# Another row order for the adaLN matrix, and its vectors loaded straight into columns

**Trace summary.** The page is one execution under the profiler, slowest core; times in us unless marked ns, Lnnn a source line. Parts: engine busy times, 40 slices in busy tenths (PEclk is TensorE's granted clock), DMA queues, the critical chain, the costliest instruction groups (busy, mean ns, idle before and its releaser), DMA issues.

```text
span 889.5 us, 6314 instructions; the slowest of 8 cores (884.9 to 889.5 us)
## 1 busy us (share of the span) xinstructions
PE 666.9 (75%) x2729; PEld 250.4 (28%) x2729; DVE 216.7 (24%) x231; ACT 102.4 (12%) x161; POOL 35.2 (4%) x37
## 2 busy tenths in 40 slices
PE   0567569999999668877796977777876776667765
PEld 0132114434466212234242422222322222122111
DVE  0011104556877767244033100000000001000001
ACT  0633008001000111231031000001000001000000
POOL 4000001100800000000000000000000000000000
PEclk9776868999988858999988898999999799998999
DMA  9999999999999999999999999999999999999995
GB/s 275 324 346 344 349 335 328 342 340 326 340 344 345 327 342 341 321 345 337 340 337 338 339 344 348 339 346 343 345 344 347 335 342 346 346 345 340 307 343 199
DMA packets 35164, 297.14 MB, mean 334 GB/s; under 512 B 3948, under 2 KB 4664, under 8 KB 10048
## 3 DMA queue, kind: packets, MB, share of 16 engines
q1 hardware_dynamic: 34128, 296.27, 97.8%
q10 hardware_dynamic: 496, 0.43, 0.2%
q0 software_dynamic: 512, 0.05, 0.1%
HBM read 296.20 MB, written 0.52 MB: 334 GB/s over the span
## 4 chain that ended last, share of the span: by engine, by line
DMA 80%; PE 12%; DVE 5%; SPq 1%; ACT 1%; issue 1%; another core or an unknown queue 0%; DVEq 0%; ACTq 0%
DMA stage<-in_w_ada 20%; DMA broad<-in_w_up 16%; DMA broad<-in_w_gate 8%; DMA stage<-in_w_in 8%; DMA wide<-in_w_ada 6%; DMA stage<-in_w_down 6%; DMA broad<-in_w_down 6%; DMA broad<-in_w_out 6%; PE PS L1459 5%; DMA xtok<-in_ctx 5%; PE PS L1149 3%; DVE acc L878 2%; PE PS L1171 1%; DVE acc_first L878 1%; SPq L540 1%; PE PS L1280 1%
## 5 line engine op out<-in xcount | busy, mean ns | idle before, releaser
L1459 PE MATMUL PS<-broad,h 128*64 128x512 f32 x704 | 192.5, 660 | 61.3 <-DMA broad<-in_w_up 35.7
L1219 PE MATMUL PS<-stage,xT 128*128 128x512 f32 x320 | 145.3, 614 | 1.7 <-ACT rawB L629 1.7
L1459 PEld LDWEIGHTS PS<-broad,h 128*64 128x64 f32 x704 | 59.8, 149 | 191.0 <-issue 95.8
L1219 PEld LDWEIGHTS PS<-stage,xT 128*128 128x128 f32 x320 | 62.4, 197 | 82.3 <-issue 78.7
L878 DVE SCALAR_TENSOR_TENSOR acc<-stage,sil,acc 128x2048 f32<-128x2048 f32 x30 | 70.8, 2361 | 37.7 <-DMA stage<-in_w_ada 37.5
L1171 PE MATMUL PS<-wide,silp 128*32 128x512 f32 x256 | 47.2, 875 | 40.7 <-DMA wide<-in_w_ada 39.8
L1108 DVE COPY both<-PS 128x512 f32<-128x512 f32 (+1 forms) x6 | 3.8, 682 | 256.1 <-PE PS L1459 256.1
L1149 PE MATMUL PS<-broad,hid 128*64 128x512 f32 x192 | 48.7, 656 | 20.7 <-DMA broad<-in_w_down 19.2
L1149 PE MATMUL PS<-stage,hid 128*64 128x512 f32 x144 | 34.6, 603 | 17.4 <-DMA stage<-in_w_down 17.4
L1257 PE MATMUL PS<-stage,own 128*32 128x512 f32 (+1 forms) x256 | 30.7, 597 | 13.9 <-DMA stage<-in_w_in 13.7
L878 DVE SCALAR_TENSOR_TENSOR acc_first<-stage,sil,acc_first 128x2048 f32<-128x2048 f32 x15 | 36.7, 2447 | 10.8 <-DMA stage<-in_w_ada 10.6
(11 more groups left out here) (196 smaller groups left out, 386.3 us busy)
## 6 DMA issues: line engine op xcount, KB each, us to landing
stage<-in_w_ada SPq DMA_DIRECT2D x64, 1024.0 KB, 19.4
wide<-in_w_ada SPq DMA_DIRECT2D x16, 2048.0 KB, 28.8
stage<-in_w_in SPq DMA_DIRECT2D x32, 1024.0 KB, 26.8
broad<-in_w_gate SPq DMA_DIRECT2D x16, 2048.0 KB, 32.5
broad<-in_w_up SPq DMA_DIRECT2D x16, 2048.0 KB, 36.2
broad<-in_w_down SPq DMA_DIRECT2D x12, 2048.0 KB, 32.3
stage<-in_w_down SPq DMA_DIRECT2D x18, 1024.0 KB, 13.2
broad<-in_w_out SPq DMA_DIRECT2D x8, 2048.0 KB, 26.1
```

What stands on the lines that cost most here:

```text
L1219: last = mm(PS[:, bank, :], xT[:, k, P * t:P * t + P], columns(k), start=(k == 0), stop=(k == KC - 1))
L1459: last = mm(PS[half_rows(q % 2), q // 2, :], h2[:, k, :], w[:, c:c + BANK], start=(k == 0), stop=(k == KC - 1))
```

**Old kernel.**

| | before |
|---|---|
| time, median of 3 | 890.56 us (890.41 to 891.57) |
| profiled execution, its own time | 891.25 us |
| span of the slowest core | 889.5 us (cores 884.9 to 889.5) |
| TensorE, matmul | 666.9 us, 75% |
| VectorE | 216.7 us, 24% |
| ScalarE | 102.4 us, 12% |
| moved by DMA | 297.14 MB, mean 334 GB/s |
| share of the chain that ended last: DMA, TensorE, VectorE | 80%, 12%, 5% |
| of it, loads of the adaLN matrix | 20% (`stage`) and 6% (`wide`) |

**Computes.**

```python
silu_c = jax.nn.silu(c)               # (1, 2048)
silu_cc = jax.nn.silu(c_ctx)          # (2048,)
mod = (silu_c @ w_ada[l] + b_ada[l])[:, None, :]
mod_c = silu_cc @ w_ada[l] + b_ada[l] # 6 blocks of 2048 columns
sh1, sc1, gt1, sh2, sc2, gt2 = jnp.split(mod, N_MOD, axis=-1)
h = rms_norm(x, g_mix_pre) * (1 + sc1) + sh1
...
p = h @ w_in
...
y = jnp.concatenate([oa, ob, oc], axis=-1) @ w_out
x = x + gt1 * rms_norm(y, g_mix_post)
h2 = rms_norm(x, g_ffn_pre) * (1 + sc2) + sh2
x = x + gt2 * rms_norm(swiglu(h2, w_gate, w_up, w_down), g_ffn_post)
```

**Change tried.** The rows of the adaLN matrix are dealt to the partitions in another order: load k now brings row 16p+k to partition p, so the rows of one load stand 16 rows apart (786,432 bytes) and not next to each other (49,152 bytes). Number, size and order of the loads stay, and so does the piece of each partition (16 KiB or 8 KiB). The product must then find c[16p+k] on partition p in column k. This is how c and c_ctx lie in HBM if partition p takes 16 consecutive numbers, so each is loaded directly into `colA` as 128 pieces of 64 bytes, where it was 16 pieces of 512 bytes and a transpose. The transpose and its copy remain for the 96 rows of the bias. ScalarE waits for the four first loads themselves, and not for that copy.

```diff
-        v_ada = a["w_ada"].rearrange("(k p) n -> p k n", p=P)
+        v_ada = a["w_ada"].rearrange("(p k) n -> p k n", p=P)
...
-            ld(rows[96:112, 0, :], a["c"].rearrange("o (r n) -> (o r) n", n=P))
-            ld(rows[112:128, 0, :], a["c_ctx"].rearrange("(r n) -> r n", n=P))
+            ld(colA[:, 96:112], a["c"].rearrange("o (p k) -> (o p) k", p=P))
+            ld(colA[:, 112:128], a["c_ctx"].rearrange("(p k) -> p k", p=P))
             ld(ident[:], a["ident"])
             ld(rows[0:96, 0, :], a["b_ada"].rearrange("(r n) -> r n", n=P))
-            act.wait_ge(cols_ready, 1)
+            act.wait_ge(first_in, 16 * N_FIRST)
             act.wait_ge(setup, 1)
             nc.scalar.activation(sil[:], colA[:, 96:128], ACT.Silu).then_inc(silu_ready, 1)
...
-            nc.vector.tensor_copy(colA[:], PS[:, 7, 0:P]).then_inc(cols_ready, 1)
+            nc.vector.tensor_copy(colA[:, 0:96], PS[:, 7, 0:96]).then_inc(cols_ready, 1)
...
-            nc.tensor.transpose(PS[:, 7, 0:P], rows[:, 0, :], ident[:]).then_inc(rows_turned, 1)
+            nc.tensor.transpose(PS[:, 7, 0:96], rows[0:96, 0, :], ident[0:96, 0:96]).then_inc(rows_turned, 1)
```

**Forecast.** DMA was taken to bound the kernel while the adaLN loads run. From 890.6 us, less 1.7 for the read rate, plus 0.8 for small pieces, the late first product being absorbed, it forecast 889.7 us, range 885.5 to 894.5.

**After the run.** The kernel needs nearly the same time, 0.16% more.

Over 22 runs of each on the same chips, the median was 892.92 us (890.23 to 907.65) with the change and 891.28 us before. The ratio is 1.0016, with a 95% interval of [1.0009, 1.0024]: 1.4 us slower, between 0.8 and 2.1 us. One run of each kernel (907.65 and 909.91 us) was about 2% longer, that of the changed one with a lower granted clock on one die (0.77 to 0.78); medians hold such runs, ratios leave them out. That is too little for one trace against another. The profiled execution of the changed kernel took 890.85 us, less than the 891.25 us of the one before. So the traces show where things moved, and the price has to come from repeated runs.

A forecast was written before the change was run, and what follows sets the result against it.

The forecast's parts named there:

- That DMA bounds the kernel there: While the adaLN loads run, the 16 DMA engines have packets under way 0.99 of the time, moving 339 to 340 GB/s.
- The read rate: In the adaLN loads, the new row order reads 100.7 MB at 341.5 and not 339.5 GB/s, saving 1.7 us; sign uncertain.
- The engines' time for the small pieces: At the first loads, 14 more small pieces per DMA engine at 57 ns each cost 0.8 us.
- The delay of the first product: At the start, the first product begins at 33 to 38 us, not 21.93; TensorE's 39.8 us of load waits absorb it.
- That the row order could be read worse: In the adaLN loads, rows 786 KB apart read at 336 GB/s cost 3.1 us more; with the start, 894.5 us.

**Why the prediction was wrong.**

The forecast was 889.7 us against 890.56 before, a gain of 0.9 us; the whole change lost 1.4 us (0.8 to 2.1). The main cause of the outcome is that the change adds work to DMA engines that are full from start to end, in two places that are each small. Reading the matrix once with its rows 786 KB apart takes 0.56 us longer (six readings by themselves: 1812.8 and not 1809.5 us; 0.1 to 1.0 us for one), and the 224 added 64-byte pieces cost about 0.57 us (1536 more such pieces, whose arrival nothing waited for: 3.9 us). Together that is 1.1 us of the 1.4. Each half of the change also made the kernel slower when it was put in alone: the row order by 0.6 to 2.4 us, the small pieces by 0.8 to 2.7 us.

- **That DMA bounds the kernel there: right.** From 20 to 300 us, while the adaLN loads ran, the engines had packets under way 0.99 to 1.00 of the time before and 0.98 to 1.00 after.
- **The read rate: the step that failed, in its sign.** The prediction saw the loads of w_gate and w_up, which already deal distant rows to neighbouring partitions, run at 344 GB/s and the adaLN loads at 339 to 340, and credited a third of the difference to the row order, a gain of 1.7 us. (Its sum took 2.0 of the 4.5 GB/s; a third would have been 1.3 us.) But the loads differ in more than that: in the size of a partition's piece (16 and 12 KiB, against 8 KiB for 64 of the 80 adaLN loads), in the distance between partitions (352 against 768 KiB), and in what runs beside them. With the row order as the only difference it costs 0.56 us per reading. With the row order changed alone the whole kernel took 0.6 to 2.4 us more. The miss of this term, 2.3 us, is as large as the miss of the forecast. The Trainium skill, "DMA: Bandwidth & Descriptors", section "Latency and other measured facts", states for copies of 128 partitions by 16 KiB between HBM tensors 207 GB/s at a row pitch of 512 KiB, 164 at 2 MiB and 103 at 4 MiB, against a full rate of 214 with a padded pitch, and offers channel aliasing as an inference that is not verified. Here the loads went to SBUF, the pitch went from 48 to 768 KiB, three times a power of two at either, and the loss was 0.2% of the read time (0.56 of about 299 us). The direction agrees, the size is far smaller; no run here tells whether the same mechanism is behind it.
- **The engines' time for the small pieces: right in size, in part by luck.** 0.8 us was forecast from the time that the packets of the first loads' queue took, 57 ns each out of a share rounded to 0.2%. With 1536 more pieces the price was 41 ns each (26 to 56), or 0.57 us for the change's, and part of it may be a first product that was late in that run. But the added packets themselves took only 11 ns each. Beyond that the trace shows time in which no packet was under way (from 30 to 90 us the engines' share was 0.97 and not 1.00), and by 100 us 2.0 us of loading were lost. So the number came out near, and not by the way it was worked out. The Trainium skill, "DMA: Bandwidth & Descriptors", section "Why small descriptors are slow (HBM only)", names a fixed overhead per packet and per descriptor; that pieces cost time though they carry hardly any bytes agrees with it.
- **The delay of the first product: wrong in size, right in effect.** 33 to 38 us was forecast and 24.75 measured on the slowest core (25.8 on the mean of the cores, 4.3 us later than before). The forecast took the whole landing time of the old small loads as a price per piece, 1.1 to 1.2 us; the last small load landed 3.3 us later (4.7 on the mean of the cores) for 14 more pieces per engine, 0.24 to 0.34 us each. That did not matter for the time: a start at 34.7 us with nothing else changed took 889.62 us against 889.79. It would have mattered had the pieces been more. With 768 more of them, awaited, the product began at 54.6 us, the load queue ran dry and the kernel took 897.5 us.
- **That the row order could be read worse: forecast as the way to the slower side, and the way it went.** The price put on it was 3.1 us; the reading alone measured 0.56 us.

What stays open: the row order alone and the pieces alone each made the kernel about 1.5 to 1.8 us slower, as much as both together. Their intervals begin at 0.6 and 0.8 us, just above the 0.56 and 0.57 us of the sized prices. Much of the gap lies in the metric, which is the slowest of eight cores: on the mean of the cores the row order alone cost 0.6 us and the pieces alone 0.8 us (standard errors 0.2 to 0.3), which fits the sized prices and the 1.4 us of the whole. Why the halves cost the slowest core more than the mean core, and the whole no more than a half, is not settled.

**What to carry to other kernels.**

In this kernel, which keeps its DMA engines full from start to end, small pieces cost time though nothing waited for their arrival, and a first product about 12 us later was free while loads were still queued. Price the two separately, and see how long the queue lasts. Do not take a small piece's price from its own time in the queue's record: here that was 11 of 41 ns. In a control run, look at which engine issues the added loads, and what stands behind them on it. Don't take the effect of an access pattern from other loads of the same kernel that also differ in piece size and company; measure one pattern against the other in loads alone, by turns in one run, and again with the turns exchanged. For effects of a tenth of a per cent, take repeated runs for the price and multiply the suspected cost.

**What the runs showed of the hardware.**

Small pieces also set neighbouring cores apart. The mean difference between the spans of cores 0 and 1, 2 and 3, 4 and 5, 6 and 7 was 3.0 us before, 3.3 us with the row order alone or the late start alone, 4.0 us with the small pieces alone, and 6.6 us with 768 more awaited pieces. With 1536 more pieces whose arrival nothing waited for it was 4.4 us, against 3.6 before on that chip. With the small pieces alone the mean core was 0.8 us slower and the slowest 1.6 us. In the changed kernel's trace the two cores of each such pair moved unequal parts from 20 to 30 us: 271 and 348, 287 and 340, 282 and 342, 293 and 338 GB/s; before it was 334 and 305, 336 and 310, 304 and 343, 344 and 308. The Trainium skill, "HBM Reference", section "Specifications (TRN2)", states that two cores share the bandwidth of one HBM domain, about 358 GB/s each. The 344 GB/s of a full stretch here lie under that; no run here had one core of a pair idle.

The loads alone grew faster within a run without being changed: the six passes in the old order fell from 302.6 to 298.2 us, of which the start of the first explains only a part. A comparison of patterns by their place in one run has to be balanced.
